# Moving modulation units and a table load in the weight stream of a hybrid mLSTM / Fourier step, and building q's input block by block

## The edit

In the stream, `mod2` units move: three of them stood ahead of the last wkT unit (and a fourth behind o 0), now two stand ahead of it and a third behind o 0; later ones move by a place or so. The load of the second part of the tables, which was issued just ahead of the last wkT unit, is issued behind o 0. VectorE takes the units in other groups between its other work: one instead of two before the gates, two directly behind the scan rows, and so on. The own tokens `ho` are modulated block by block (128 channels each), the latent columns on VectorE and the context columns on ScalarE, with the 1 added to the bias of sc1 beforehand; TensorE takes the first q unit as each block is ready. The transposes of the modulation row start when its first half has been copied, and go to PSUM bank 6.

```diff
-among([("q", i) for i in range(4)] + [("wkT", i) for i in range(4)] + [("o", 0)], {3: 0, 4: 1, 5: 2, 8: 3})
-among([("o", i) for i in range(1, 8)], {0: 4, 2: 5, 4: 6, 6: 7})
-among([("wf", i) for i in range(4)], {0: 8, 2: 9})
+among([("q", i) for i in range(4)] + [("wkT", i) for i in range(4)] + [("o", 0)], {4: 0, 6: 1, 8: 2})
+among([("o", i) for i in range(1, 8)], {0: 3, 1: 4, 3: 5, 5: 6, 6: 7})
+among([("wf", i) for i in range(4)], {1: 8, 3: 9})
...
-among(MIXED, {3: 12})
+among(MIXED, {1: 12})
...
-            load_units(16, UNIT["wkT", 3])
+            load_units(16, UNIT["mod2", 2])
             sp.dma_start(table_sb[:, rows_end_at:table_w], tables[:, rows_end_at:table_w]).then_inc(tables_in, 16)
-            load_units(UNIT["wkT", 3], len(STREAM))
+            load_units(UNIT["mod2", 2], len(STREAM))
...
+            def first_q_tiles(outs):
+
+                w = unit("q", 0)
+                for r in range(2):
+                    for k in range(KD):
+                        if r == 0:
+                            pe.wait_ge(ho_ok, k + 1)
+                            pe.wait_ge(ho_ctx_ok, k + 1)
+                        ins = mm(outs[r][:, 0:T], w[:, r * D + k * P:r * D + (k + 1) * P], ho[:, k, :], start=k == 0,
+                                 stop=k == KD - 1)
+                ins.then_inc(unit_done, 1)
...
-            pe.wait_ge(mod_row_ok, 1)
             for c in range(4):
-                ins = nc.tensor.transpose(psum[:, 7, c * P:(c + 1) * P], mod_row[:, c * P:(c + 1) * P], ident)
+                pe.wait_ge(mod_row_ok, c // 2 + 1)
+                ins = nc.tensor.transpose(psum[:, 6, c * P:(c + 1) * P], mod_row[:, c * P:(c + 1) * P], ident)
             ins.then_inc(modT_done, 1)
 
             pe.wait_ge(xT_ok, 2 * ST)
-            pe.wait_ge(ho_ok, 2)
-            for i in range(H):
+            first_q_tiles(half((4, 5), 0))
+            for i in range(1, H):
                 two_tiles("q", i, half((4, 5), i), lambda k: wide(ho, k))
...
-            A(mod_row[:], psum[:, 7, :], ACT.Copy).then_inc(mod_row_ok, 1)
-
-            act.wait_ge(mod_ok, 2)
+            for c in (slice(0, 2 * P), slice(2 * P, 4 * P)):
+                A(mod_row[:, c], psum[:, 7, c], ACT.Copy).then_inc(mod_row_ok, 1)
+
+            act.wait_ge(xo_in, 16)
+            act.wait_ge(mod_ok, 1)
+            for k in range(KD):
+                A(ho[:, k, own[1]], xo[:, k, own[1]], ACT.Identity, bias=mod[:, k, 1:2],
+                  scale=mod[:, KD + k, 1:2]).then_inc(ho_ctx_ok, 1)
...
+            first_sc = sml("bmod")[:, KD:2 * KD]
+            chain(V.tensor_scalar(first_sc, first_sc, 1.0, None, ALU.add))
+            v.wait_ge(xo_in, 16)
             v.wait_ge(modT_done, 1)
...
-            V.tensor_scalar(mod[:, KD:2 * KD, :], mod[:, KD:2 * KD, :], 1.0, None, ALU.add).then_inc(mod_ok, 1)
-            v.wait_ge(mod_ok, 2)
-            v.wait_ge(xo_in, 16)
-            for g in range(2):
-                ins = V.tensor_tensor(ho[:, :, own[g]], xo[:, :, own[g]], wide(sc1(g), g), ALU.mult)
-            chain(ins)
-            for g in range(2):
-                V.tensor_tensor(ho[:, :, own[g]], ho[:, :, own[g]], wide(sh1(g), g), ALU.add).then_inc(ho_ok, 1)
+            for k in range(KD):
+                V.tensor_scalar(ho[:, k, own[0]], xo[:, k, own[0]], mod[:, KD + k, 0:1], mod[:, k, 0:1], ALU.mult,
+                                ALU.add).then_inc(ho_ok, 1)
...
-            mod_units(0, 2)
+            mod_units(0, 1)
...          # behind the scan rows:
+            mod_units(1, 3)
...          # behind mT; behind selbig; behind w_c; behind the scores times w; behind og:
-            mod_units(2, 3)
+            mod_units(3, 4)
...
-            mod_units(3, 4)
+            mod_units(4, 5)
...
-            mod_units(4, 5)
+            mod_units(5, 6)
...
-            mod_units(5, 7)
+            mod_units(6, 8)
...
-            mod_units(7, 10)
+            mod_units(8, 10)
...          # among the mixed units:
-                if n in (0, 5):
-                    mod_units(11 + n // 5, 12 + n // 5)
+                if n in (0, 2):
+                    mod_units(11 + n // 2, 12 + n // 2)
```

More of the change, by code:

```diff
@@ L322, in build @@
         xT_done, xT_ok, mod_row_ok, modT_done = sem("xT_done"), sem("xT_ok"), sem("mod_row_ok"), sem("modT_done")
+        ho_ctx_ok = sem("ho_ctx_ok")
         c_done, y_stored = sem("c_done"), sem("y_stored")
@@ L371, in build @@
         per_head = lambda ap: ap.rearrange("p (h t) -> p h t", h=H)
-        sc1 = lambda g: mod[:, KD:2 * KD, g:g + 1]
-        sh1 = lambda g: mod[:, 0:KD, g:g + 1]
         block = ctx.enter_context(nc.Block())
@@ L980, in _ @@
             pool.wait_ge(erow_ok, 1)
-            pool.wait_ge(mod_ok, 2)
+            pool.wait_ge(mod_ok, 1)
             step = 0
@@ L1070, in _ @@
             V.tensor_tensor(mod[:, 0:2 * KD, :].rearrange("p (j c) g -> p c j g", j=4),
-                            psum[:, 7, :].rearrange("p (c j x) -> p c j x", c=4, j=4)[:, :, :, 0:2],
+                            psum[:, 6, :].rearrange("p (c j x) -> p c j x", c=4, j=4)[:, :, :, 0:2],
                             across(sml("bmod")[:, 0:2 * KD]).unsqueeze(3).broadcast_to([P, 4, 4, 2]), ALU.add).then_inc(mod_ok, 1)
             v.wait_ge(mod_ok, 1)
-            V.tensor_scalar(mod[:, KD:2 * KD, :], mod[:, KD:2 * KD, :], 1.0, None, ALU.add).then_inc(mod_ok, 1)
-            v.wait_ge(mod_ok, 2)
-            v.wait_ge(xo_in, 16)
-            for g in range(2):
-                ins = V.tensor_tensor(ho[:, :, own[g]], xo[:, :, own[g]], wide(sc1(g), g), ALU.mult)
-            chain(ins)
-            for g in range(2):
-                V.tensor_tensor(ho[:, :, own[g]], ho[:, :, own[g]], wide(sh1(g), g), ALU.add).then_inc(ho_ok, 1)
+            for k in range(KD):
+                V.tensor_scalar(ho[:, k, own[0]], xo[:, k, own[0]], mod[:, KD + k, 0:1], mod[:, k, 0:1], ALU.mult,
+                                ALU.add).then_inc(ho_ok, 1)
             v.wait_ge(pos_done, 4)
@@ L1093, in mod_units @@
                 for i in range(first, end):
-                    row_dots("mod2", i, 2 * (MOD1 + i), 2 * i, modj[(i >= 2) + (i >= 10)][:], mod2_used)
-            mod_units(0, 2)
+                    row_dots("mod2", i, 2 * (MOD1 + i), 2 * i, modj[(i >= 5) + (i >= 10)][:], mod2_used)
+            mod_units(0, 1)
             seqs = (slice(0, NL), slice(NL, NT))
```

## The computation

```python
def trunk_layer(x, mod, l, p, init, fourier_fn):
    sh1, sc1, g1, sh2, sc2, g2 = jnp.split(mod, 6, axis=-1)
    h = x * (1 + sc1) + sh1
    out, finals = mixer(h, l, p, init, fourier_fn)
    x = layer_norm(ALPHA * x + g1 * out, p['ln_gain'][l, 0], p['ln_bias'][l, 0])
    h2 = x * (1 + sc2) + sh2
    a, u = jnp.split(h2 @ p['w_ffn_in'][l], 2, axis=-1)
    f = (jax.nn.silu(a) * u) @ p['w_ffn_out'][l]
    x = layer_norm(ALPHA * x + g2 * f, p['ln_gain'][l, 1], p['ln_bias'][l, 1])
    return x, finals

def mixer(h, l, p, init, fourier_fn):
    proj = h @ p['w_in'][l]
    q, k, v, o, gt, uf, ga, gb = jnp.split(proj, SPLITS, axis=-1)
    ...   # 4 heads, gates, bidirectional chunked mLSTM with per-direction scans
    y_a = (hn * og).reshape(B, S, DM).astype(h.dtype) @ p['w_branch_a'][l]
    y_b = fourier_fn(uf) @ p['w_branch_b'][l]
    merged = jax.nn.sigmoid(ga) * y_a + jax.nn.sigmoid(gb) * y_b
    return merged @ p['w_out'][l], finals
```

## Baseline

| | |
|---|---|
| median of 3 | 416.57 us (415.76 to 429.24) |
| the profiled execution | 418.63 us |
| its span on the slowest core | 416.8 us (cores: 409.9 to 416.8) |
| PE busy | 381.8 us (92%) |
| DVE busy | 285.8 us (69%) |
| ACT busy | 161.0 us (39%) |
| DMA | 127.33 MB, mean 305 GB/s |
| mean granted TensorE clock | 0.963 to 0.972 |

### One profiled run, no edit

How to read it: one execution, slowest core, us unless ns; L and a number is a source line. 1 busy time by engine, 2 the same in 40 slices (tenths; PEclk the granted TensorE clock), 3 DMA queues, 4 the chain that set the end, 5 groups by cost and what they waited for, 6 DMA issues and landing times.

```text
span 416.8 us, 5903 instructions; the slowest of 8 cores (409.9 to 416.8 us)
## 1 busy us (share of the span) xinstructions
PE 381.8 (92%) x2439; PEld 304.0 (73%) x2439; DVE 285.8 (69%) x402; ACT 161.0 (39%) x210; POOL 39.2 (9%) x59
## 2 busy tenths in 40 slices
PE   4968799699999999999996999999999989999992
PEld 1845398698899979989863579999666556665651
DVE  1000337634699979878759767745998999887785
ACT  3500302510084020237245430004657667676560
POOL 0000199200000000000000000000001900000000
PEclk9995899989999999999998899999999999999997
DMA  7999999994699999999997999999999999999921
GB/s 194 322 334 332 340 332 329 337 337 177 203 324 344 325 340 340 317 329 344 333 325 251 314 338 339 317 312 329 315 342 331 316 334 318 335 343 338 355 104 31
DMA packets 18719, 127.33 MB, mean 305 GB/s; under 512 B 2226, under 2 KB 2514, under 8 KB 3940
## 3 DMA queue, kind: packets, MB, share of 16 engines
q1 hardware_dynamic: 17908, 124.12, 89.4%
q0 software_dynamic: 784, 2.84, 2.4%
HBM read 126.08 MB, written 0.87 MB: 305 GB/s over the span
## 4 chain that ended last, share of the span: by engine, by line
PE 58%; DMA 21%; DVE 12%; issue 4%; ACT 2%; SPq 2%; DVEq 0%; ACTq 0%
PE psum L447 22%; PE psum L424 11%; PE psum L669 8%; PE psum L671 7%; PE psum L670 7%; DMA ring<-in_w_wkT 7%; DMA ring<-in_w_mod 6%; DMA ring<-in_w_ffn_out 5%; DMA ring<-in_w_wf 3%; DVE ring_lo L1310 3%; DVE modj L1062 2%; PE psum L491 2%; ACT w_hi L937 1%; DVE ring L1062 1%; SPq L388 1%
## 5 line engine op out<-in xcount | busy, mean ns | idle before, releaser
L1310 DVE TENSOR_TENSOR ring_lo<-ring,w_hi 128x2048 fp32r<-128x2048 f32 (+1 forms) x40 | 88.0, 2214 | 19.7 <-ACT w_hi L937 18.5
L937 ACT ACTIVATE w_hi<-ring 128x2048 fp32r<-128x2048 f32 (+1 forms) x40 | 71.2, 1788 | 55.2 <-PE psum L447 23.9
L447 PE MATMUL psum<-ho,ring 128*128 128x112 f32 (+1 forms) x640 | 72.6, 275 | 2.4 <-issue 2.4
L447 PEld LDWEIGHTS psum<-ho,ring 128*128 128x128 f32 x640 | 72.2, 192 | 2.9 <-issue 2.6
L1062 DVE SCALAR_TENSOR_TENSOR modj<-ring,crow 128x1024 f32<-128x1024 f32 x32 | 39.4, 1232 | 7.9 <-DMA ring<-in_w_mod 7.8
L1062 DVE SCALAR_TENSOR_TENSOR ring<-ring,crow 128x1024 f32<-128x1024 f32 x32 | 39.0, 1220 | 0.0
L669 PE MATMUL psum<-w_hi,h_hi 128*80 128x512 f32 x88 | 35.3, 401 | 1.3 <-DVE ring_lo L1310 1.3
L671 PE MATMUL psum<-w_hi,h_lo 128*80 128x512 f32 x88 | 34.6, 394 | 0.0
L670 PE MATMUL psum<-ring_lo,h_hi 128*80 128x512 f32 x88 | 34.5, 392 | 0.0
L1250 DVE TENSOR_TENSOR ring_lo<-ring,v_hi 128x2048 fp32r<-128x2048 f32 x12 | 27.2, 2283 | 10.2 <-ACT v_hi L916 10.2
L916 ACT ACTIVATE v_hi<-ring 128x2048 fp32r<-128x2048 f32 x12 | 22.8, 1915 | 21.1 <-PE psum L671 21.1
(11 more groups left out here) (258 smaller groups left out, 588.7 us busy)
## 6 DMA issues: line engine op xcount, KB each, us to landing
ring<-in_w_mod SPq DMA_DIRECT2D x24, 1024.0 KB, 22.6
ring<-in_w_ffn_in SPq DMA_DIRECT2D x22, 1024.0 KB, 19.7
ring<-in_w_ffn_out SPq DMA_DIRECT2D x11, 1024.0 KB, 22.0
ring<-in_w_o SPq DMA_DIRECT2D x8, 1024.0 KB, 21.7
ring<-in_w_wv SPq DMA_DIRECT2D x8, 1024.0 KB, 10.7
ring<-in_w_wa SPq DMA_DIRECT2D x8, 1024.0 KB, 10.7
ring<-in_w_q SPq DMA_DIRECT2D x4, 1024.0 KB, 33.3
ring<-in_w_wkT SPq DMA_DIRECT2D x4, 1024.0 KB, 28.8
```

The lines of the kernel that those rows point to most:

```text
L447: ins = mm(out[:, 0:x.shape[1]], w, x, start=n == 0, stop=n == len(pairs) - 1)
L937: A(w_hi[n % NS][:, cols], ring[:, u % RING, cols], ACT.Copy).then_inc(hi_ok, 1)
L1310: V.tensor_tensor(ring_lo[:, slot, cols], ring[:, slot, cols], w_hi[n % NS][:, cols].bitcast(F32), ALU.subtract).then_inc(lo_ok, 1)
```

## Measured

Change in run time: -1.4%.

| | before | after |
|---|---|---|
| median | 416.16 us (414.62 to 429.24, 4 runs) | 409.85 us (409.05 to 409.96, 4 runs) |
| ratio to before | | 0.9856, 95% interval 0.9824 to 0.9889 |
| spans of the profiled execution's cores | 409.9 to 416.8 us | 399.4 to 408.2 us |

A forecast was written before the change was run, and what follows sets the result against it. TensorE was taken to set the pace where the change acts, with 8.8 us of streaming needed to keep its gain. 6.2 us in front and 2 us among the mixed units made about 8: 409.0 us, range 404.5 to 414.5.

The forecast's parts named there:

- 6.2 us were forecast in front: Stages before the mixed units: TensorE saves 6.2 us, from the last wkT units landing in time and q starting sooner.
- 2 us among the mixed units: Seventh mixed unit: no modulation unit stands before it, TensorE awaited its lower part 3.5 us; 2 us counted.
- the wkT wait: Last wkT units: landing before TensorE asks gives back 2.9 us, 0.34 before the third, about 1.6 of clock.
- The earlier start of q: First q unit: starts on the first block, not after four whole-tensor operations, so about 1.4 us sooner.
- The stream's 8.8 us: Loads after 94 us, DMA share 58% for 21 us: earlier VectorE reads bring back 8.8 us of streaming.
- TensorE's gain would be lost at the end: Kernel end: without the regained streaming, the last weight unit, 22.86 us behind a full queue, would cancel TensorE's gain.

## Afterwards

### Why the time fell as forecast, and why most of the reasons were wrong

The forecast was 409.0 us and the kernel takes 409.85. The sum was about right because a term that was sized too small made up for others that were too large: 6.2 us were forecast in front and 2 us among the mixed units, and the runs gave 1.6 and 5.1. That the number came out is in good part luck.

**The main cause, sized at 2 us, is 5 us.** The mixed units are the wv and C weights, for which TensorE waits for a lower part (`ring_lo`) from VectorE each time. Before the change VectorE took the thirteenth modulation unit between the lower parts of the sixth and the seventh mixed unit. With only this unit moved, in the stream and on VectorE, the kernel before took 410.44 us against 415.53 (ratio 0.9881), and with only this undone the changed kernel took 414.09 us against 415.53 (0.9962). ScalarE's upper part of the seventh mixed unit, and then VectorE, on core 3 of the kernel before:

```profile
218.66 1.92 ACT L916 ACTIVATE v_hi<-ring 128x2048 fp32r<-128x2048 f32 x1 [0.88 <-PE psum L671]
```
```profile
217.82 2.29 DVE L1250 TENSOR_TENSOR ring_lo<-ring,v_hi 128x2048 fp32r<-128x2048 f32 x1 [3.27 <-ACT v_hi L916]
220.02 1.22 DVE L1062 SCALAR_TENSOR_TENSOR modj<-ring,crow 128x1024 f32<-128x1024 f32 x1
...
223.46 1.22 DVE L1062 SCALAR_TENSOR_TENSOR ring<-ring,crow 128x1024 f32<-128x1024 f32 x1
...
224.61 0.69 DVE L1265 COPY v_own<-psum 128x512 f32<-128x512 f32 x1
225.21 2.28 DVE L1250 TENSOR_TENSOR ring_lo<-ring,v_hi 128x2048 fp32r<-128x2048 f32 x1
```

Four passes, 4.6 us together, from 220.02 to 224.61 us, and a short copy stand ahead of the lower part that TensorE needs, while its upper part was ready at 220.58 us. TensorE and the clock it was granted then:

```profile
227.64 0.69 PE L669 MATMUL psum<-v_hi,ph_hi 128*80 128x512 f32 x1 [3.53 <-DVE ring_lo L1250]
```
```profile
228.00:238.00 10.00, 10.00 (x34) 5.91 (x33) 7.56 (x7) 3.83 (x2) 0.00 (x0) 0.74 1.00 319
```

TensorE idles 3.53 us and then runs the next ten microseconds at a mean 0.74 of its clock. Core 3 is the worst of the eight here: all have the same wait, and on the other seven the mean over the ten microseconds behind it is 0.83 to 0.85. The stage took 60.6 us on core 3 and 59.6 on the median core, against 54.2 on all cores with the unit moved. On the two cores of the changed kernel with this part undone whose clock did not fall behind the wait it took 58.2 us. So of the 5.3 us of the median core about 4.0 are the wait and about 1.4 the clock. After the change, on core 3, the same four passes run from 199.67 to 204.25 us, behind the lower part of the third mixed unit, where three units are already prepared, and nobody waits:

```profile
199.67 1.22 DVE L1078 SCALAR_TENSOR_TENSOR modj<-ring,crow 128x1024 f32<-128x1024 f32 x1
...
204.25 4.49 DVE L1265 TENSOR_TENSOR ring_lo<-ring,v_hi 128x2048 fp32r<-128x2048 f32 x2
...
211.74 2.29 DVE L1265 TENSOR_TENSOR ring_lo<-ring,v_hi 128x2048 fp32r<-128x2048 f32 x1 [3.00 <-ACT v_hi L932]
```

The step that failed is the size of this term: the wait of 3.5 us was in the list of waits, but I took off part of it and added nothing for the clock behind it, which I had counted for the wkT wait. The Trainium skill, "TensorE: Matmul & The Clock Gate", Part 1, says that the throttled state is the default and that activity releases it. The traces agree in that a low clock follows this wait on all eight cores of the kernel before (3.53 us, then 0.74 on core 3), but on two cores with this part undone it does not. The same page, under "Architectural detail", says that VectorE's queue is strictly first in, first out. The trace agrees: the lower part began 4.6 us behind the moment at which its input was ready (225.21 against 220.58 us).

The same fault can be made elsewhere: with VectorE taking the second and third modulation unit of the changed kernel later, together with the fourth, ahead of `selbig` (the gates, ready to be spread over the partitions), TensorE waited 2.6 us for `selbig` and the kernel took 414.32 us.

**The wkT wait, sized at 4.8 us, is worth 1 to 2.** The wkT units are the weights that TensorE takes behind the gates. The forecast read the slowest core, core 3, where TensorE idled 2.90 us for the last wkT unit and then ran slowly. The mechanism is right, since no core of the changed kernel waits for a wkT unit. The size failed: only two of the eight cores had that wait, the others 0 to 1.5 us, and the median core gained 1.1 us from the gates to the scores (22.4 to 21.3). With the order of the stream up to the wf units and the place of the table load put back, the kernel took 410.75 us against 415.04 of before; by the ratios (0.9906 against 0.9856) that order is worth 0.5%, 2 us, with intervals that overlap. The two cores with the long wait, 3 and 6, are also the two that came from the start of q to the gates soonest (14.4 and 16.0 us, the others 17.1 to 17.4), as their clock was low there for the shortest time. That fits TensorE asking for the wkT units sooner than their loads allow, which was not tried by itself. In the run with the old order put back it is again the core with the quickest q (14.9 us) that waited, 2.8 us at once; the quickest core of the changed kernel, also 14.9 us, did not wait.

**The earlier start of q, sized at 1.4 us, gave nothing back.** q did start 1.6 us sooner after the copy of the modulation row (2.1 against 3.7 us), but reached the gates 0.7 us later (21.6 against 20.9 us). The first q unit ran at 1.2 GHz, and the clock stayed low longer: on core 5, where q started at 47.21 us, it was at 0.50 until 58 us, while with the tokens modulated as a whole and q started at 48.72 us it was at 1.00 from 54 us. That kernel took 409.2 us, ratio 0.9841, no slower than the changed one. The core profiles of all eight kernels show the same: with the tokens modulated block by block the low clock covers 8.8 to 11.5 us of q on 31 cores of 40, with them modulated as a whole 3.3 to 6.5 us on 21 of 24. On the few cores whose clock did not fall during q the way from the copy to the gates took 17.0 us block by block and 17.9 to 18.1 us as a whole, so the part gives most of the forecast gain where the clock stays up, and the clock takes it back elsewhere. Why the clock rises later was not tried: the earlier start, the waits on single blocks and the narrower matmuls of the first unit (80 columns instead of 112) came together.

**The stream's 8.8 us were not needed.** The forecast held that TensorE's gain would be lost at the end unless the gap in the loads was closed, since the last load took 22.86 us behind a full queue. That step is refuted by the kernel before with only the mixed unit moved: the DMA share from 94 to 115 us was still 0.74 on core 0 and 0.69 to 0.84 on all cores, and 5.1 us reached the end. The 8.8 us were also those of core 3, which had the deepest gap (share 0.58; the median of the eight cores was 0.80, 4 us). There was a reserve later in the stream: at 200 us it idled in the kernel before (share 0.88 on core 3, 0.86 to 0.95 on all, against 0.99 to 1.01 with the unit moved), as its queue waited for slots of mixed units that TensorE was late to use and of modulation units that VectorE had not read. The gap in front cost only what came late at once, the wf units, the weights behind the o units: 0.7 us on the median core, 3.5 us on the worst. How far that carries was seen when the slot of one modulation unit was reloaded only after VectorE had used three more: with the share down to 0.29 to 0.67 the kernel took 417.75 us. Even there the loss lay where units landed late, between the first broadcast matmul and wb (52.5 us against 46.3), and from wb to the end nothing was lost (251.3 us against 251.2).

**What the sum is.** The mixed unit alone gives 1.19% and all else alone 0.38%; together 1.57%, and the change measured 1.44% with an interval of 0.3% to each side.

**What stays open.** In the profiles of the changed kernel and of the five variants made from it the modulation row is copied at 43.3 to 43.9 us (median core), in those of the kernel before and of the one with only the mixed unit moved at 44.7 and 44.6. Within each profile the cores lie up to 3.2 us apart, and there is one profile of each, so this 1 us may be chance. The change has nothing that acts ahead of that point on the loads, and I did not find a cause; if it is real, it is part of the 1.6 us of the rest.

### What to carry to other kernels

Side work on VectorE belongs where the stage has units prepared ahead, not between two steps that TensorE awaits one by one; price such a wait as its length plus the low clock behind it, here 5.3 us for 3.5. Before a wait is put into a sum, look how many cores have it: of one seen on the slowest core and one other, sized at 4.8 us, 1 to 2 us came back. A gap in the loads costs only when something arrives late because of it, so look for a later stretch where the stream idles before counting the gap as lost.

### What the runs showed of the hardware

After a start of q at 47.21 us the granted clock of core 5 was 0.50 from 50 to 58 us, although TensorE was busy all the time; starting at 48.72 us, with wider matmuls and no waits between them, it was back at 1.00 by 54 us. After the same idle time of 3.53 us among the mixed units core 3 showed a mean of 0.74 over the next ten microseconds in the kernel before, and 1.00 in the changed kernel with that stage undone, where the stage took 58.2 us instead of 60.6. Of the sixteen cores with this wait in these two kernels, fourteen show the low clock behind it. An idle time of 2.63 us, ahead of the matmuls that read `selbig`, was followed by the low clock on all eight cores of the kernel in which VectorE took three modulation units ahead of it; one of 1.75 us late in the kernel, between 318 and 336 us, on four of the 64 core profiles. So an idle time of one length does not always cost the clock, and shorter ones can.
